# Finer dependence marks and a new tap order in a hybrid attention/FFN encoder block

## The diff under test

The one mark of a `tgv` third becomes one for the gate half and one for the value half; the taps run gate, value, gate, value instead of gate, gate, value, value. `aT` has a mark for each chunk and half instead of each half. In the input projection `hT` has a mark per tile, and the writes into `QT`, `KT` and `VA` go to several marks. No arithmetic changes.

```diff
+            b_qkw = [[S.buf() for _ in range(NH)] for _ in range(2)]
+            b_vw = [S.buf() for _ in range(NT)]
...
-b_hT = [S.buf(), S.buf()]
+b_hT = [[S.buf() for _ in range(4)] for _ in range(2)]
...
-                             [b_hT[hs]] + b_win, [b_pc3[bank]])
+                             b_hT[hs] + b_win, [b_pc3[bank]])
...
-                                 [b_pc3[bank]], [b_qk])
+                                 [b_pc3[bank]], [b_qkw[kind][hh]])
...
-                         [b_pt], [b_hT[hs]])
+                         [b_pt], [b_hT[hs][tt]])
...
-                             [b_hT[hs]] + b_win, [bpv[0]])
+                             [b_hT[hs][tt]] + b_win, [bpv[0]])
...
-                         [bpv[0]], [b_v])
+                         [bpv[0]], [b_vw[t]])
...
-            b_aT = [S.buf(), S.buf()]
+            b_aT = [[S.buf(), S.buf()] for _ in range(NCH)]
...
-b_tgv = [S.buf(), S.buf(), S.buf()]
+b_tgv = [[S.buf(), S.buf()] for _ in range(3)]
...
                             S.op(ACT, lambda e, gv=gv, ch=ch, s3=s3, pp=pp: e.activation(out=tgv[s3][:, gv, :], in_=pp[:, gv * 512 + 1:gv * 512 + 257], func=AF.Identity, scale=wcv[:, 1, ch:ch + 1], bias=wcv[:, 3, ch:ch + 1]),
-                                 [bpp[gv], b_const], [b_tgv[s3]])
-                        for gv in range(2):
-                            ch = i + gv * NCH
-                            S.op(DVE, lambda e, gv=gv, ch=ch, s3=s3, pp=pp: e.scalar_tensor_tensor(out=tgv[s3][:, gv, :], in0=pp[:, gv * 512:gv * 512 + 256], scalar=wcv[:, 0, ch:ch + 1], in1=tgv[s3][:, gv, :], op0=ALU.mult, op1=ALU.add),
-                                 [bpp[gv], b_const, b_tgv[s3]], [b_tgv[s3]])
-                            S.op(DVE, lambda e, gv=gv, ch=ch, s3=s3, pp=pp: e.scalar_tensor_tensor(out=tgv[s3][:, gv, :], in0=pp[:, gv * 512 + 2:gv * 512 + 258], scalar=wcv[:, 2, ch:ch + 1], in1=tgv[s3][:, gv, :], op0=ALU.mult, op1=ALU.add),
-                                 [bpp[gv], b_const, b_tgv[s3]], [b_tgv[s3]])
+                                 [bpp[gv], b_const], [b_tgv[s3][gv]])
+                        for tap, off in ((0, 0), (2, 2)):
+                            for gv in range(2):
+                                ch = i + gv * NCH
+                                S.op(DVE, lambda e, gv=gv, ch=ch, s3=s3, pp=pp, tap=tap, off=off: e.scalar_tensor_tensor(out=tgv[s3][:, gv, :], in0=pp[:, gv * 512 + off:gv * 512 + off + 256], scalar=wcv[:, tap, ch:ch + 1], in1=tgv[s3][:, gv, :], op0=ALU.mult, op1=ALU.add),
+                                     [bpp[gv], b_const, b_tgv[s3][gv]], [b_tgv[s3][gv]])
...
-                        S.op(ACT, lambda e, p3=p3: e.activation(out=tgv[p3][:, 0, :], in_=tgv[p3][:, 0, :], func=AF.Silu), [b_tgv[p3]], [b_tgv[p3]])
+                        S.op(ACT, lambda e, p3=p3: e.activation(out=tgv[p3][:, 0, :], in_=tgv[p3][:, 0, :], func=AF.Silu), [b_tgv[p3][0]], [b_tgv[p3][0]])
...
-                             [b_tgv[p3]], [b_aT[ph_]])
+                             [b_tgv[p3][0], b_tgv[p3][1]], [b_aT[pi_][ph_]])
...
-                                 [b_aT[j // 2], b_Wdn], [b_pc3[half]], inc=(i == NCH - 1))
+                                 [b_aT[i][j // 2], b_Wdn], [b_pc3[half]], inc=(i == NCH - 1))
```

More of the change, by code:

```diff
@@ L307, in build_program @@
                 hT = [S.sb("hT%d" % i, [128, KC, 512], BF16) for i in range(2)]
-                b_xt = [S.buf(), S.buf()]; b_xn = [S.buf(), S.buf()]; b_hT = [S.buf(), S.buf()]
+                b_xt = [S.buf(), S.buf()]; b_xn = [S.buf(), S.buf()]; b_hT = [[S.buf() for _ in range(4)] for _ in range(2)]
                 b_junk = S.buf(); b_ss = [S.buf(), S.buf()]
@@ L659, in build_program @@
             b_x1 = [S.buf() for _ in range(NX1)]
-            b_aT = [S.buf(), S.buf()]
-            b_wup = [S.buf(), S.buf(), S.buf()]; b_tgv = [S.buf(), S.buf(), S.buf()]; b_junk2 = S.buf(); b_ssE = [S.buf() for _ in range(4)]
+            b_aT = [[S.buf(), S.buf()] for _ in range(NCH)]
+            b_wup = [S.buf(), S.buf(), S.buf()]; b_tgv = [[S.buf(), S.buf()] for _ in range(3)]; b_junk2 = S.buf(); b_ssE = [S.buf() for _ in range(4)]
             d_gf, d_xt, d_stg = S.dsem("gf"), S.dsem("xtF"), S.dsem("stgF")
```

## What the kernel has to compute

```python
h = rmsnorm(x, g_mix);  z = h @ w_in            # q, k, v, u;  x is (4096, 1024) per core
o_da = diff_attention(q, k, v, lam, slopes)     # 4 heads
o_ft = fourier_mix(u, w_ft)                     # 4 groups
x = x + concat(o_da, o_ft) @ w_out
h = rmsnorm(x, g_ffn)
up = w_conv[0]*hp[:-2] + w_conv[1]*hp[1:-1] + w_conv[2]*hp[2:] + b_conv   # hp = pad(h @ w_up), width 2*2816
gate, val = up[..., :2816], up[..., 2816:]
x = x + (silu(gate) * val) @ w_down
y = rmsnorm(x, g_final)
```

## Where the time went without the edit

| | |
|---|---|
| time, median of 2 runs | 3929.5 us (3886.99 to 3972.0) |
| the profiled execution's own time | 3777.79 us |
| its span on the slowest core | 3776.2 us |
| PE busy | 3013.9 us (80%) |
| ACT busy | 2239.0 us (59%) |
| DVE busy | 1890.3 us (50%) |
| POOL busy | 300.4 us (8%) |
| 2250 to 3776 us (the MLP and the end of the Fourier mixing): PE, DVE, ACT busy | 1309.35, 929.05, 756.45 us |

### Profiler output for the unedited kernel

One profiled execution on the slowest core, in us unless ns is written; L12 is line 12 of the kernel. 1 busy time (PEld: TensorE's weight loads), 2 busy tenths in 40 slices (PEclk: granted clock), 3 DMA queues, 4 the chain that ended last, 5 costly groups with the idle time before them and its releaser, 6 DMA issues. The chain is left out here.

```text
span 3776.2 us, 67272 instructions; the slowest of 8 cores (3765.7 to 3776.2 us)
## 1 busy us (share of the span) xinstructions
PE 3013.9 (80%) x21944; PEld 1689.3 (45%) x21944; DVE 1890.3 (50%) x4438; ACT 2239.0 (59%) x3205; POOL 300.4 (8%) x414
## 2 busy tenths in 40 slices
PE   0057768898978898988698989588889898888988
PEld 0023334554545454545243434254645555464554
DVE  0112232344433335343588888364846557484664
ACT  0223327898978898988476767353635445363553
POOL 0000000000000000000110000020302112030211
PEclk9989998999989999999699999799999999999999
DMA  4921100000000000000110000222322323232221
GB/s 106 314 97 55 52 17 1 2 2 2 2 1 1 1 2 2 1 2 1 50 51 23 1 1 1 90 90 79 124 79 92 105 85 114 79 122 79 101 101 62
DMA packets 75027, 206.76 MB, mean 55 GB/s; under 512 B 30391, under 2 KB 31031, under 8 KB 72638
## 3 DMA queue, kind: packets, MB, share of 16 engines
q1 hardware_dynamic: 74110, 200.36, 16.1%
q0 software_dynamic: 576, 2.10, 0.2%
HBM read 174.13 MB, written 28.31 MB: 54 GB/s over the span
## 5 line engine op out<-in xcount | busy, mean ns | idle before, releaser
L504 PE MATMUL pc<-VA,Eb 128*128 128x129 bf16 x8192 | 676.8, 225 | 104.0 <-DVE Oul L510 101.0
L494 ACT ACTIVATE Eb<-pb,colb 128x1024 bf16<-128x1024 f32 x512 | 585.6, 1144 | 141.3 <-PE pb L488 98.0
L504 PEld LDWEIGHTS pc<-VA,Eb 128*128 128x128 bf16 x8192 | 488.9, 99 | 367.7 <-issue 343.4
L494 ACT ACTIVATE Eb<-pa,colb 128x1024 bf16<-128x1024 f32 x512 | 587.0, 1146 | 32.2 <-PE pa L488 28.3
L737 PE MATMUL pa<-h2T,wup 128*128 128x258 bf16 x2816 | 377.8, 279 | 44.6 <-ACT h2T L700 12.2
L737 PE MATMUL pb<-h2T,wup 128*128 128x258 bf16 x2816 | 368.6, 274 | 25.5 <-DVE tgv L747 2.8
L768 PE MATMUL pc<-Wdn,aT 128*128 128x512 bf16 x1408 | 319.5, 388 | 25.4 <-POOL aT L753 20.6
L753 POOL TENSOR_TENSOR aT<-tgv 128x256 bf16<-128x256 f32 x352 | 255.9, 727 | 1054.3 <-ACT tgv L752 971.4
L737 PEld LDWEIGHTS pa<-h2T,wup 128*128 128x128 bf16 x2816 | 256.1, 99 | 156.0 <-issue 121.8
L737 PEld LDWEIGHTS pb<-h2T,wup 128*128 128x128 bf16 x2816 | 252.5, 97 | 132.0 <-issue 101.2
L614 ACT ACTIVATE tab<-Ci,nbias 128x512 bf16<-128x512 int32 x256 | 184.8, 722 | 131.3 <-DVE Ci L613 78.6
(11 more groups left out here) (152 smaller groups left out, 3926.3 us busy)
## 6 DMA issues: line engine op xcount, KB each, us to landing
wup<-wup_s SPq DMA_DIRECT2D x176, 512.0 KB, 3.7
stg<-w_up SPq DMA_DIRECT2D x8, 2816.0 KB, 13.0
xt<-x SPq DMA_DIRECT2D x32, 512.0 KB, 3.8
x<-x SPq DMA_DIRECT2D x32, 512.0 KB
y<-x SPq DMA_DIRECT2D x32, 512.0 KB, 2.6
wup_s<-wbig SPq DMA_DIRECT2D x2, 5632.0 KB, 25.9
stgD<-w_down SPq DMA_DIRECT2D x22, 512.0 KB, 4.1
stg<-w_in SPq DMA_DIRECT2D x8, 1024.0 KB, 6.5
```

Of the source, the lines that this page charges most:

```text
L494: S.op(ACT, lambda e: e.activation(out=Eb[:, es, :, :].rearrange("p c n -> p (c n)"), in_=ps[:, 0:1024], func=AF.Exp, bias=colb[:, h, a + ...
L504: S.op(PE, lambda e, c=c, j=j, ap=ap: e.matmul(ap, lhsT=Eb[:, es, c, j * 128:(j + 1) * 128], rhs=VA[:, kt, h, :], start=(grp_first and (c ...
```

## Forecast, written ahead of the run

VectorE's taps were taken to bound the up-projection, then the gate-bank loop; 81 us there plus 20 us at the down-projections gave about 101 us, 2.7% of 3778 us, carried with slightly more to 3929.5 us: 3810 us, range 3690 to 3875.

## On the chip

Change in run time: -3.5%.

The changed kernel takes 3659.74 us (median of 11 runs, lowest 3642.19). The kernel before has 3871.6 us (median of 10 runs, the two from before the prediction among them; lowest 3781.53). Some executions of either kernel lie higher because the cores of one die or both are granted a lower TensorE clock (the first two of the kernel before, 3886.99 and 3972.0, lie as high as those); without them the ratio is 0.9651, 95% interval 0.9603 to 0.9699: 3.5% faster. In the profiled executions the span of the slowest core falls from 3776.2 to 3651.1 us, by 125 us.

A forecast was written before the change was run, and what follows sets the result against it.

The forecast's parts named there:

- VectorE sets the pace of the units, then the loop through the gate bank does.: Up-projection: VectorE's taps set the pace, 2.17 us a unit; afterwards the gate-bank loop does, 3.87 us for two units.
- 0.23 us per unit, 81 us.: Up-projection: each of the 352 units shortens by 0.23 us, a gain of 81 us in all.
- 8 x 2.44 us at the down-projection.: Each of the 8 down-projections waits 2.44 us for GpSimd's last product; a mark per chunk covers it, 20 us.
- A little more if the clock gains from fewer pauses.: Whole kernel: a gain a little above 2.7% if the clock gains from fewer pauses; no size given.
- 3690 to 3875 us; 3810.: Whole kernel's timed run: range and expected time, the gain's share and slightly more carried over to 3929.5 us.
- Almost nothing in the input projection.: Input projection: almost no gain, since TensorE waits there for normalised rows, which the change leaves alone.

## Afterwards

### Why the prediction was right in its mechanism and off in its base and its size

**The main cause.** The kernel got faster because the up-projection's 352 units shrank from 4.31 to 3.71 us per pair: 107.6 us summed over the 8 blocks. With the 20.6 us of waits at the down-projection and 1.2 us elsewhere, less a start of the stage that came 4.1 us later, this is the span's 125 us. Before, one dependence mark stood for the gate and the value half of a buffer, so each VectorE tap waited for the tap before it, also where they touch different halves (0.59 us a step instead of 0.40), and the first tap waited for ScalarE's value pass. Both waits are gone. With the shared mark put back alone the kernel took 3787.6 us at the lowest, no faster than before the change (3775.28). With the old tap order put back alone it took 3681.64 us against 3642.19; with a wait for the value pass put back at the first gate tap alone, 3719.58 us. So the marks carry the gain, and the new order adds to it, but only on top of them: the units sum to 783.7 us in the kernel before, 711.1 with the new marks and the old order, and 676.9 with both (means of cores 4 to 7).

**"VectorE sets the pace of the units, then the loop through the gate bank does."** Right. The loop is this: TensorE fills the gate and the value bank, ScalarE and VectorE work on them, and only when the second gate tap has ended may TensorE fill that gate bank again. After the change the loop closes on the timeline: two load groups 1.67, from the last load to the value pass 0.38, the pass 0.57, hand-over 0.10, one tap step 0.40, the gate tap 0.48, release of the bank 0.12: 3.72 us for two units, and 3.71 were measured. Moving the gate tap one step later made it 4.10.

**"0.23 us per unit, 81 us."** Too small: 107.6 us were measured, 0.31 per unit. The term that was mis-sized is the loop, put at 3.87 us for two units and measured at 3.71: the hand-over from the last load to ScalarE's pass was 0.38 us and not 0.43, the release of the bank to TensorE 0.12 and not 0.22. Both had been read in the first block of the kernel before. The release is 0.22 us in the first block alone, in both kernels; in the other seven blocks it was 0.12 already before the change, as these rows of the second block show (2680.72 - 2680.12 - 0.48):
```profile
2680.12 0.48 DVE L747 SCALAR_TENSOR_TENSOR tgv<-pb,wcv,tgv 128x256 f32<-128x256 f32 x1
...
2680.72 0.79 PEld L737 LDWEIGHTS pb<-h2T,wup 128*128 128x128 bf16 x8 [0.19 <-issue]
```
In the first block of the changed kernel two units took 3.82 us; why its release is longer was not tested. Two smaller terms were not what the rows gave: the loads were put at 1.65 us (two groups of 0.79 in the rows; 1.67 measured) and the tap step at 0.42 (0.40 in the rows and after).

**"8 x 2.44 us at the down-projection."** Right: these waits for GpSimd's last product summed to 20.6 us and are gone; with the marks of `aT` put back alone they return (2.10 us each on core 7) and the kernel takes 3668.07 us at the lowest against 3642.19.

**"A little more if the clock gains from fewer pauses."** The clock gained; on the slowest core the time did not. In the windows behind the wait (us, PE busy and count, the other engines, PEclk) the kernel before shows:
```profile
2572.70:2576.20 3.50, 3.45 (x9) 1.27 (x10) 0.85 (x4) 0.42 (x1) 0.73 (x1) 0.51 0.02 5
2580.00:2583.00 3.00, 3.00 (x15) 1.36 (x14) 0.00 (x0) 0.00 (x0) 0.00 (x0) 1.00 0.00 0
```
and the kernel after, at the same place:
```profile
2561.30:2564.80 3.50, 3.50 (x19) 1.60 (x18) 2.33 (x8) 1.38 (x4) 1.71 (x3) 1.00 0.12 44
```
After TensorE's 2.44 us pause the granted clock was 0.51, the lower level (1.2 GHz): 9 matmuls in 3.5 us. Without the pause it stayed at 1.00 (2.4 GHz): 19 matmuls. The pause did not always bring the fall: in the sixth and seventh block of the kernel before a pause of 2.55 us left the first 44 matmuls at 9.66 us, as fast as without one (11.01 to 12.48 us in the other six):
```profile
3396.97 9.66 PE L768 MATMUL pc<-Wdn,aT 128*128 128x512 bf16 x44 [2.55 <-POOL aT L753]
```
The Trainium skill, in "Perfetto Trace Analysis", section "Matmul Optimizations", puts as a rule that TensorE's power follows its use and matmuls should run back to back. By the granted clock this trace agrees in six of the eight blocks. The down-projection's matmuls took 319.5 us before and 309.1 after, 10.4 less. But the last tile of a block then waited longer for its rows of x (lines of the MLP, before and after):
```profile
L699 PE MATMUL pt<-ident,xn 128*128 128x128 bf16 x224 | 19.9, 241 | 46.0 <-ACT h2T L700 46.0
```
```profile
L701 PE MATMUL pt<-ident,xn 128*128 128x128 bf16 x224 | 19.9, 241 | 55.5 <-ACT h2T L702 55.5
```
VectorE's waits for the loads of x grew from 57.4 + 29.8 to 68.9 + 33.8 us, and TensorE's idle at the block's last transpose by 9.5 us. So on this core, the slowest, that stage kept its 500 us. That TensorE simply reached a load whose own chain is the limit there fits this; no run tested it. Over all eight cores the stage shortened by 5.2 us in the mean; how much of that is the clock's is open.

**"3690 to 3875 us; 3810."** This is the step that failed, and the larger error: the base. The gain of about 101 us had been worked out on a profiled run of 3778 us, and its share was then carried, "and slightly more", to the first two timed runs, 3929.5 us in the median. In 13 later runs the kernel before has a median of 3780.55 us: the base was 149 us too high, and that is most of the 150 us between 3810 and 3659.74. The sum itself, 3778 - 101 = 3677 us, was 17 us above the measured median and 35 above the lowest time, but it lay below the range's own lower end, 3690. As a share, 3.0% had been forecast and 3.5% was measured; of the 3.0% the sum gave 2.7, and the rest had no term behind it, so that part of the nearness is luck. The forecast should have started from the profiled run, 4% below the timed median, from which all its terms had been read.

**"Almost nothing in the input projection."** Right: 340.7 us before, 341.7 after.

### What to carry to other kernels

A mark that stands for two independent halves puts a wait of an engine on itself between them; the trace shows it as two distances between the starts of equal instructions (0.59 and 0.40 us here) while the rows of idle time hardly name it: of 37.4 us of idle before these taps in the kernel before, they put 0.9 us down to the tap before.
```profile
L747 DVE SCALAR_TENSOR_TENSOR tgv<-pa,wcv,tgv 128x256 f32<-128x256 f32 x352 | 170.1, 483 | 37.4 <-DVE tgv L745 0.9
```
Give the halves marks of their own first, then order the instructions so that dependent ones aren't neighbours: either alone gives less, and the order alone gave nothing here. When the pace-setting engine is relieved, add up the next loop hand-over by hand-over, read each hand-over in more than one block (0.22 us in the first, 0.12 in the others here), and put the forecast on the time of the run whose trace was read.

### What the runs showed of the hardware

A VectorE tap of 0.48 us (128x256, float32) that waits for the tap before it starts 0.59 us after that tap's start; one with no such wait starts 0.40 us after it, before the other has ended. Four taps in the order gate, value, gate, value took 2.25 us with one shared mark, where each waits for the one before, and 1.66 us with a mark for each half, where none waits for its neighbour. The Trainium skill, "VectorE: DVE Perf Modes", section "The DRAIN you can't avoid", reports a chain of eight copies that took the same time with a semaphore after each and with one after the last only. The Trainium skill, under the same title, section "Rules for kernel authors", advises to save operations and not semaphores. Those were copies; these taps differ by 0.19 us a step, and for them the measurement decides.
